# Two-part down weights in a mixture-of-experts stage, with gathers one block further ahead

### Which function is being tuned?

```python
    top_p, top_i = lax.top_k(eprob, TOP_K)
    top_p = top_p / jnp.sum(top_p, axis=-1, keepdims=True)
    w_local = jnp.sum(jax.nn.one_hot(top_i, EXPERTS_PER_GROUP, dtype=f32) * top_p[..., None], axis=1)
    gates = (g_onehot[:, :, None] * w_local[:, None, :]).reshape(T, N_EXPERTS) * p_group
    y = jnp.zeros_like(t)
    for e in range(N_EXPERTS):
        hid = jax.nn.silu(t @ w_gate[e]) * (t @ w_up[e])
        y = y + gates[:, e:e + 1] * (hid @ w_down[e])
```

### What was edited?

- Down: hidden rows (hT) and down weights (mdraw) are split into high and low parts, and twelve one-pass matmuls take the place of four float32 ones. ACT writes the high weights (mdhi, one buffer, 128x2048), DVE the low ones (mdlo) and the low hidden rows (hTlo).
- Gathers: three are issued ahead, and gather(b+3) stands before the wait for block b's copies.
- Router: loops over small slices become single operations on wider tiles; the index matmuls read float32r one-hots that two operations write; the transposes of the logits come ahead of the second group of row transposes.
- Final combine: ACT scales the first row, DVE adds the scaled second one, and TensorE only transposes.

```diff
 # TensorE
     def pe_expert_down(pe, b):
-        pe.wait_ge(ht_copied, b + 1)
-        pe.wait_ge(m_draw[b % 3], 16 * (b // 3 + 1))
+        pe.wait_ge(ht_low, b + 1)
+        pe.wait_ge(d_lo, b + 1)
...
         for half in range(2):
+            out = ps[2 + half][:].rearrange("p (n c) -> p n c", n=4)
             for j in range(2):
-                ins = nc.tensor.matmul(ps[2 + half][:].rearrange("p (n c) -> p n c", n=4), hT[b % 2][:, j, :],
-                                       mdraw[b % 3][:, 4 * half:4 * half + 4, j, :], start=j == 0, stop=j == 1)
+                w_hi, w_lo = (w[:, 4 * half:4 * half + 4, j, :] for w in (mdhi, mdlo))
+                nc.tensor.matmul(out, hTlo[b % 2][:, j, :], w_hi, start=j == 0, stop=False)
+                nc.tensor.matmul(out, hT[b % 2][:, j, :], w_lo, start=False, stop=False)
+                ins = nc.tensor.matmul(out, hT[b % 2][:, j, :], w_hi, start=False, stop=j == 1)
...
         for q in range(QT):
-            pe.wait_ge(y_in[q], 16)
+            pe.wait_ge(y_whole, q + 1)
...
-                    for w in range(2):
-                        ins = nc.tensor.matmul(ps[4 * (q % 2) + half][:, m % 4 * P:m % 4 * P + P],
-                                               yab[q][:, w, m * P:(m + 1) * P], diag[:, w, q, :], start=w == 0,
-                                               stop=w == 1)
+                    ins = nc.tensor.transpose(ps[4 * (q % 2) + half][:, m % 4 * P:m % 4 * P + P],
+                                              yab[q][:, 0, m * P:(m + 1) * P], ident)
...
         for k in range(2 * QT):
-            ins = nc.tensor.matmul(ps[7][:, 256:256 + N_BLOCK], rtb[:, k * P:(k + 1) * P],
-                                   rtb[:, 1024 + N_BLOCK * k:1024 + N_BLOCK * (k + 1)], start=k == 0,
-                                   stop=k == 2 * QT - 1)
+            ins = nc.tensor.matmul(ps[1][:, 320:321 + N_BLOCK], row_hot[:, k // QT, k % QT, :],
+                                   blk_hot[:, k // QT, k % QT, :], start=k == 0, stop=k == 2 * QT - 1)
 # ACT, end of the loop over blocks (after the copy of block b - 1's output), and the final combine
+            if b < N_BLOCK:
+                if b == 0:
+                    act.wait_ge(dyn_ready, 1)
+                act.wait_ge(m_draw[b % 3], 16 * (b // 3 + 1))
+                nc.scalar.activation(mdhi[:], mdraw[b % 3][:], ACT.Copy).then_inc(d_hi, 1)
+        for q in range(QT):
+            act.wait_ge(y_in[q], 16)
+            nc.scalar.activation(yab[q][:, 0, :], yab[q][:, 0, :], ACT.Copy, scale=rtc[:, 416 + q:417 + q]
+                                 ).then_inc(y_scaled, 1)
 # DVE, in the loop over blocks: before the tokens of b + 1, and after the copy of block b - 1's output
+            if b >= 1:
+                dve.wait_ge(ht_copied, b)
+                nc.vector.tensor_tensor(hTlo[(b - 1) % 2][:].rearrange("p n c -> p (n c)"),
+                                        ps[6][:, (b - 1) % 2 * 256:(b - 1) % 2 * 256 + 256],
+                                        hT[(b - 1) % 2][:].bitcast(F32).rearrange("p n c -> p (n c)"), ALU.subtract
+                                        ).then_inc(ht_low, 1)
...
+            if b < N_BLOCK:
+                dve.wait_ge(d_hi, b + 1)
+                nc.vector.tensor_tensor(mdlo[:], mdraw[b % 3][:], mdhi[:].bitcast(F32), ALU.subtract).then_inc(d_lo, 1)
+        def whole(q):
+            dve.wait_ge(y_scaled, q + 1)
+            nc.vector.scalar_tensor_tensor(out=yab[q][:, 0, :], in0=yab[q][:, 1, :], scalar=rtc[:, 420 + q:421 + q],
+                                           in1=yab[q][:, 0, :], op0=ALU.mult, op1=ALU.add).then_inc(y_whole, 1)
 # DVE, router: ranks of the experts (other loops over slices are folded alike)
-        for j in range(4):
-            pj = es[:, :, j:j + 1]
-            do(nc.vector.tensor_tensor(tmp, bc(pj, [P, QT, 4]), es, ALU.is_gt))
-            do(nc.vector.tensor_tensor(rank, rank, tmp, ALU.add))
-            if j < 3:
-                n = 3 - j
-                do(nc.vector.tensor_tensor(tmp[:, :, 0:n], bc(pj, [P, QT, n]), es[:, :, j + 1:4], ALU.is_equal))
-                do(nc.vector.tensor_tensor(rank[:, :, j + 1:4], rank[:, :, j + 1:4], tmp[:, :, 0:n], ALU.add))
+        own.link(nc.vector.tensor_tensor(t3[0], bc(es.unsqueeze(2), cube), bc(es.unsqueeze(3), cube), ALU.is_gt))
+        do(nc.vector.tensor_tensor(t3[1], bc(es.unsqueeze(2), cube), bc(es.unsqueeze(3), cube), ALU.is_equal))
+        do(nc.vector.tensor_tensor(t3[1], t3[1], lower, ALU.mult))
+        do(nc.vector.tensor_tensor(t3[0], t3[0], t3[1], ALU.add))
+        do(nc.vector.tensor_reduce(rank.unsqueeze(3), t3[0], AX_X, ALU.add))
...
-        for w in range(2):
-            for q in range(QT):
-                k = w * QT + q
-                nc.vector.tensor_scalar(rtb[:, k * P:(k + 1) * P], iota, at_[:, w, 0, q:q + 1], None, ALU.is_equal
-                                        ).then_inc(onehot_ready, 1)
-                nc.vector.tensor_scalar(rtb[:, 1024 + N_BLOCK * k:1024 + N_BLOCK * (k + 1)], iota[:, 0:N_BLOCK],
-                                        at_[:, w, 1, q:q + 1], token[:, w, q:q + 1], ALU.is_equal, ALU.mult
-                                        ).then_inc(onehot_ready, 1)
+        nc.vector.tensor_tensor(row_hot[:], bc(iota.unsqueeze(1).unsqueeze(1), hot),
+                                bc(at_[:, :, 0, :].unsqueeze(3), hot), ALU.is_equal).then_inc(onehot_ready, 1)
...
+        do(nc.vector.tensor_tensor(blk_hot[:], bc(iota[:, 0:N_BLOCK + 1].unsqueeze(1).unsqueeze(1), hot),
+                                   bc(at_[:, :, 1, :].unsqueeze(3), hot), ALU.is_equal))
+        nc.vector.tensor_tensor(blk_hot[:], blk_hot[:].bitcast(F32), bc(token.unsqueeze(3), hot), ALU.mult
+                                ).then_inc(onehot_ready, 1)
 # the queue that loads the down weights of block b
-                sp.wait_ge(down_done, b - 2)
+                sp.wait_ge(d_lo, b - 2)
 # GpSimd
-        gather(0)
-        gather(1)
+        for b in range(3):
+            gather(b)
         for b in range(N_BLOCK):
-            if b + 2 < N_BLOCK:
-                gather(b + 2)
+            if b + 3 < N_BLOCK:
+                gather(b + 3)
             pool.wait_ge(y_act, b + 1)
```

More of the change, by code:

```diff
@@ L257, in program @@
     hb = [sb(f"hb{k}", 0, at=w_base + (64 + k) * KB, shape=[P, 2, P]) for k in range(2)]
-    hT = [sb(f"hT{k}", 0, at=w_base + (66 + k) * KB, shape=[P, 2, P]) for k in range(2)]
+    hT = [sb(f"hT{k}", 0, F32R, at=w_base + (66 + k) * KB, shape=[P, 2, P]) for k in range(2)]
+    hTlo = [sb(f"hTlo{k}", 0, F32R, at=w_base + (68 + k) * KB, shape=[P, 2, P]) for k in range(2)]
+    mdhi = sb("mdhi", 0, F32R, at=at(0), shape=[P, KT, 2, P])
+    mdlo = sb("mdlo", 0, F32R, at=at(84), shape=[P, KT, 2, P])
     tn8 = sb("tn8", 0, at=at(56), shape=[P, KT, T])
@@ L272, in program @@
     rtb = sb("rtb", 2048, at=at(0))
-    diag = sb("diag", 0, at=at(88), shape=[P, 2, QT, P])
     rtc = sb("rtc", 576, at=at(92))
+    row_hot = sb("row_hot", 0, F32R, at=at(0), shape=[P, 2, QT, P])
+    blk_hot = sb("blk_hot", 0, F32R, at=at(4), shape=[P, 2, QT, N_BLOCK + 1])
     gidx = sb("gidx", N_BLOCK, I32, at=at(94.25))
@@ L318, in program @@
     m_dyn = sem("m_dyn")
-    idx_ready, dyn_ready, diag_ready = sem("idx_ready"), sem("dyn_ready"), sem("diag_ready")
+    d_hi, d_lo, ht_low = sem("d_hi"), sem("d_lo"), sem("ht_low")
+    m_lower, y_scaled, y_whole = sem("m_lower"), sem("y_scaled"), sem("y_whole")
+    idx_ready, dyn_ready = sem("idx_ready"), sem("dyn_ready")
     local_names = [
@@ L1459, in pe_second @@
         pe.wait_ge(tri_ready, 1)
-        nc.tensor.matmul(ps[7][:, 0:P], c("ones"), rtc[:, 256:384], start=True, stop=True).then_inc(iota_ps, 1)
+        nc.tensor.matmul(ps[1][:, 0:P], c("ones"), rtc[:, 256:384], start=True, stop=True).then_inc(iota_ps, 1)
         pe_x_block(pe, B2, G2_ROUTER, 0, 0, 2, None, ver2 + 1)
@@ L1465, in rows @@
                 pe.wait_ge(rows_sb, 2 * (q - 1))
-            elif q == 1:
-                pe.wait_ge(onehot_ready, 1)
             for m in range(KT):
@@ L1472, in pe_second @@
         rows(0)
-        rows(1)
         pe.wait_ge(S["aux_used"], 1)
@@ L1478, in pe_second @@
         ins.then_inc(S["aux_ready"], 1)
+        rows(1)
         rows(2)
@@ L1481, in pe_second @@
         pe.wait_ge(sel_ready, 1)
[L1482 to L1485, removed]
+        nc.tensor.matmul(ps[1][:, 128:196], rtc[:, 256:384], rtb[:, 1344:1412], start=True, stop=True)
+        nc.tensor.matmul(ps[1][:, 196:264], c("ones"), rtb[:, 1344:1412], start=True, stop=True).then_inc(rank_ps, 1)
+        pe.wait_ge(onehot_ready, 3)
         for k in range(2 * QT):
-            ins = nc.tensor.matmul(ps[7][:, 256:256 + N_BLOCK], rtb[:, k * P:(k + 1) * P],
-                                   rtb[:, 1024 + N_BLOCK * k:1024 + N_BLOCK * (k + 1)], start=k == 0,
-                                   stop=k == 2 * QT - 1)
```

(73 more changed lines are left out.)

### What did one profiled run look like?

How to read it: one execution, slowest core, us unless ns; L and a number is a source line. 1 busy time by engine, 2 the same in 40 slices (tenths; PEclk the granted TensorE clock), 3 DMA queues, 4 the chain that set the end, 5 groups by cost and what they waited for, 6 DMA issues and landing times.

```text
span 3680.6 us, 39432 instructions
## 1 busy us (share of the span) xinstructions
PE 3139.2 (85%) x13590; PEld 2469.1 (67%) x13590; DVE 1789.4 (49%) x2917; ACT 1209.6 (33%) x1823; POOL 1212.4 (33%) x607
## 2 busy tenths in 40 slices
PE   6999898788899979999898779899967975577777
PEld 5888586566688757888586467688736854455555
DVE  4431535576444133421645665444144988745443
ACT  3331324453333223321325452433132122223342
POOL 3444224312344424444224213244412217311221
PEclk9999889998899989999889899899978875588899
DMA  3332212103223312332221113223304620026674
GB/s 123 94 105 92 94 55 74 32 30 109 63 97 97 102 58 86 97 103 91 95 63 44 38 45 110 69 95 99 102 31 114 143 63 1 6 101 226 238 261 163
DMA packets 121884, 341.37 MB, mean 93 GB/s; under 512 B 13472, under 2 KB 49696, under 8 KB 119200
## 3 DMA queue, kind: packets, MB, share of 16 engines
q1 hardware_dynamic: 112336, 322.47, 27.6%
q0 software_dynamic: 6624, 8.41, 0.7%
q10 hardware_dynamic: 2800, 8.91, 0.6%
HBM read 330.30 MB, written 25.17 MB: 97 GB/s over the span
## 4 chain that ended last, share of the span: by engine, by line
PE 73%; DVE 15%; DMA 4%; issue 3%; ACT 3%; POOL 1%; DVEq 0%; ACTq 0%; POOLq 0%; SPq 0%
PE ps L386 18%; PE ps L387 18%; PE ps L389 17%; PE ps L421 4%; DMA xg<-x_rows,gidx 3%; PE ps L1553 3%; PE ps L1414 2%; PE ps L463 1%; PE ps L652 1%; PE ps L1525 1%; DVE xlo L602 1%; DVE rs L1813 1%; PE ps L618 1%; PE ps L747 1%; PE ps L889 1%
## 5 line engine op out<-in xcount | busy, mean ns | idle before, releaser
L2165 POOL TENSOR_TENSOR wlo<-raw,whi 128x1024 fp32r<-128x1024 f32 (+1 forms) x368 | 959.7, 2608 | 1898.0 <-ACT whi L478 1898.0
L386 PE MATMUL ps<-xlo,whi 128*128 128x512 f32 x1888 | 780.7, 413 | 128.5 <-DVEq L567 49.2
L387 PE MATMUL ps<-xhi,wlo 128*128 128x512 f32 x1888 | 769.0, 407 | 0.0
L478 ACT ACTIVATE whi<-raw 128x1024 fp32r<-128x1024 f32 (+1 forms) x368 | 409.6, 1113 | 976.5 <-PE ps L389 931.0
L386 PEld LDWEIGHTS ps<-xlo,whi 128*128 128x128 f32 x1888 | 374.8, 199 | 240.6 <-issue 94.2
L389 PE MATMUL ps<-xhi,whi 128*128 128x512 f32 x1888 | 473.1, 393 | 0.0
L387 PEld LDWEIGHTS ps<-xhi,wlo 128*128 128x128 f32 x1888 | 376.4, 199 | 76.5
L389 PEld LDWEIGHTS ps<-xhi,whi 128*128 128x128 f32 x1888 | 359.9, 191 | 76.2
L557 DVE SCALAR_TENSOR_TENSOR xa<-ps,xa 128x512 f32 x56 | 38.7, 692 | 545.4 <-PE ps L389 545.4
L386 PE MATMUL ps<-hlo,whi 128*128 128x512 f32 x704 | 275.9, 392 | 10.0 <-DVE hlo L542 10.0
L387 PE MATMUL ps<-hhi,wlo 128*128 128x512 f32 x704 | 275.4, 391 | 0.0
(11 more groups left out here) (485 smaller groups left out, 5102.4 us busy)
## 6 DMA issues: line engine op xcount, KB each, us to landing
raw<-in_gu SPq DMA_DIRECT2D x176, 512.0 KB, 3.5
raw<-in_mix SPq DMA_DIRECT2D x96, 512.0 KB, 3.6
mraw<-in_w SPq DMA_DIRECT2D x23, 2048.0 KB, 9.4
raw<-in_dn SPq DMA_DIRECT2D x64, 704.0 KB, 4.1
mdraw<-in_w SPq DMA_DIRECT2D x23, 1024.0 KB
raw<-in_w SPq DMA_DIRECT2D x32, 512.0 KB, 3.7
vb<-gla_values SPq DMA_DIRECT2D x64, 256.0 KB, 5.8
gate_rows<-tails SPq DMA_DIRECT2D x32, 256.0 KB, 4.2
```

Source lines behind the costliest of these rows:

```text
L386: nc.tensor.matmul(out, whi[:, slot, cols], rlo, start=first and t == 0, stop=False)
L387: nc.tensor.matmul(out, wlo[:, slot, cols], rhi, start=False, stop=False)
L478: nc.scalar.activation(whi[:, s, 0:n], raw[:, r, 0:n], ACT.Copy).then_inc(hi_done, 1)
L2165: nc.gpsimd.tensor_tensor(wlo[:, s, 0:n], raw[:, r, 0:n], whi[:, s, 0:n].bitcast(F32), ALU.subtract).then_inc(w_ready, 1)
```

### How fast was the old version?

| what | value |
|---|---|
| time, median of 3 runs | 3682.72 us (3676.03 to 3684.94) |
| the profiled execution: its own time, its span | 3682.8 us, 3680.6 us |
| busy over the span | PE 85%, DVE 49%, ACT 33%, GpSimd 33% |
| chain that ended last, over the span | PE 73%, DVE 15%, DMA 4%, "DMA xg<-x_rows,gidx" 3%, "PE ps L1553" 3% |
| granted TensorE clock, mean | 0.9 of full speed |

### What was expected?

The split loop through ACT and DVE was to bound the expert blocks: 14.2 us a period, +7 us over 21 periods, last block +4, router -6, combine -5, sum 0: 3683 us, range 3664 to 3706.

### Faster or slower?

Change in run time: +0.7%.

The changed kernel took 3707.09 us (median of 4 runs, 3705.07 to 3708.69) against 3681.72 us before in the same comparison: 1.007 times the time, 95% interval 1.0053 to 1.0088. It is slower by 25 us, and its time lies just above the predicted range of 3664 to 3706.

What follows compares the result with a forecast made beforehand.

Steps and rivals of the forecast that it cites:

- The loop: Expert blocks: the down-weight splits close a serial loop through ACT and DVE, 13.5 us with a 2.8 us down product.
- The down product at the fallen clock: Expert blocks: TensorE idles some 3.8 us, the clock falls after about half of the waits, adding 0.7 us on average.
- the term of 0.7: Expert blocks: average lengthening of the down product by the low clock, 0.7 us, making the period 14.2 us.
- the 2.8: Expert blocks: the down product as twelve passes of 0.23 us at full clock, 2.8 us.
- where I had 7: Expert blocks: a period of 14.2 us for 13.86, +7 us over 21 periods.
- a clock that never falls: Expert blocks: the other way, no drop of the clock at all, gives 3668 us; faster had chance 0.3.
- the strongest way to slower: Expert blocks: clock low at most down products, 15.2 us a period, 3710 us; slower had chance 0.27.
- the other terms of my sum (+4, -6, -5): Last block's split in series +4 us, router with fewer DVE steps -6, final combine as a pipeline -5.
- the old share: Expert blocks: the clock falls after about half of TensorE's waits, as in the kernel before.
- Router, combine and last block: Outside the repeating blocks: router -6 us, final combine from 16.8 to about 12.5 us (-5), last block's split about +4.
- my estimate of 11.7 us of transfers a period: Forecast for the down product put back: 4.2 MB a block, by 262 GB/s at share 0.75, sets the period.

### Why was the prediction wrong?

The main cause of the slower time is the split of the down weights. ACT must write 128x2048 high parts and DVE 128x2048 low parts for each block, and with one buffer for the high part both can start only when the previous down product is done. With the down product alone put back to four float32 matmuls, and earlier gathers, router and combine left as changed, the kernel took 3591.98 us: the split costs about 112 us (1.007 less 0.9765 of the kernel before's 3680 us), and the remainder of the change would have won 87 us.

- **The loop (right).** I forecast that the wait for the gather would go, and that a new loop would close through the output copy, high weights, low weights, the next block's low halves, the products and the low hidden rows, at 10.7 us beside the down product. The chain shows these steps in this order, 10.33 us, and TensorE idle for 3.8 and 3.4 us in turn before the down product (forecast 3.8). With the high weights double-buffered and written before the wait, ACT's 1.9 us left the chain and the time fell to 3650.37 us: the order on ACT and DVE sets the period.
- **The down product at the fallen clock (the step that failed).** I took the clock to fall about as often as in the kernel before, where 10 of 20 down products behind a wait had passes at the low clock, and added 0.7 us on average to 2.8. It fell in every down product from the second to the 21st: they took 5.5 and 4.6 us in turn, most passes spaced 0.43 us, the spacing at 1.2 GHz, for the 0.23 us of the full clock, 2.4 GHz. From the first down product (3346.71) to the 21st (3652.95) are 20 periods of 15.31 us; less 10.33 that leaves 4.98 us for the down product, where I had 3.5. At the full clock it takes 3.04 us, so the term of 0.7 measured 1.9, and the 2.8 was 0.2 short. With the one shorter period that follows, 21 periods are 15.14 us on average for 13.86 before: 27 us more, where I had 7. Filling 2.7 us of TensorE's idle time with float32 matmuls that nobody reads brought the granted clock from 0.84 to 1.00, the down product to 3.04 us, the period to 13.37 us and the time to 3669.91 us: the low clock is worth some 36 us, more than the 25 us by which the change is slower. That is close to the 3668 us that I gave for a clock that never falls. The case that I named as the strongest way to slower, 15.2 us a period, is the one that came; but I priced it wrongly, since with the other terms of my sum (+4, -6, -5) it makes 3704 us and not 3710.
- **Why half was the wrong share (in part open).** In the kernel before TensorE waited 62.4 us over 23 blocks for gathered tokens, 2.7 us each, and the clock of the stretch was 0.92. I saw that the wait would grow to 3.8 us and carried the old share over. That the idle time causes the fall is shown by the filler; what share to expect of a given wait is not, since the length alone doesn't order the runs: 3.8 and 3.4 us of waiting went with 0.84, 2.7 us with 0.92, but 1.6 to 2.0 us, with the high weights made early, with 0.90. Nor does it order the waits of one run: in the kernel before, a wait of 3.62 us left the clock at full speed, and one of 2.31 us did not. The Trainium skill's page "TensorE: Matmul & The Clock Gate", in "HAM oscillation — how this bites in real kernels", describes a loop whose waits between bursts lower the clock again in each pass, there with waits for transfers; this trace agrees, with waits for ACT and DVE (0.84 with them, 1.00 with them filled).
- **Router, combine and last block (right).** With the shorter router the first gather left at 3317.82 us for 3324.23, 6.4 us earlier (forecast 6). With the combine as a pipeline it is 25.5 us from the last output copy to the end for 29.6, 4.1 less (forecast 5). With the last block's split in series it is 8.18 us from the second-last to the last down product for 4.67, 3.5 more (forecast 4).
- **What I didn't ask.** The gathers seem to be the part that wins. Without the splits TensorE alone is the chain, at the full clock and 10.2 us a period against 13.86 before; over 21 periods that is 77 of the 87 us. No run has the earlier gathers as its only change, so their share is read from the chain and not shown alone. With the splits, putting the gathers back gave 3699.24 us, no loss to be told from zero: the split took the whole of their gain.

### What carries over to other kernels?

Before one-pass matmuls replace float32 ones, count what the splits cost the engines that make them and where in the loop they stand: here 0.4 us of TensorE at the full clock (3.44 to 3.04) was bought with 1.9 us of ACT and 2.3 us of DVE in series. When a change moves a wait on TensorE and makes it longer, price the work behind the wait at the low clock first, and take the full clock as the lucky case. A part that gains should be timed without the other parts of the change: the earlier gathers alone were hidden by the loop that came with them.

### What did the runs show of the hardware?

More work made TensorE faster: three matmuls a period that nobody reads kept the clock at 1.00 over 285 us. The fall can come behind the gap, while TensorE is at work. With the high weights made early and an idle time of 1.9 us, one down product began with passes 0.23 us apart and went over to 0.43 in its middle, as the chain shows:

```profile
3500.96 0.23 PE ps L1556
3501.19 0.29 PE ps L1557
3501.49 0.43 PE ps L1558
```

The length of a wait doesn't tell alone whether the clock falls. These are two waits for gathered tokens in the kernel before (in brackets: idle, and what ended it):

```profile
3452.68 1.97 PE L1525 MATMUL ps<-con,xg 128*128 128x128 f32 x8 [2.31 <-DMA xg<-x_rows,gidx]
3454.43 4.37 PE L1553 MATMUL ps<-mdraw,hT 128*128 128x512 f32 x8
...
3570.53 1.09 PE L1525 MATMUL ps<-con,xg 128*128 128x128 f32 x8 [3.62 <-DMA xg<-x_rows,gidx]
3571.47 3.60 PE L1553 MATMUL ps<-mdraw,hT 128*128 128x512 f32 x8
```

Behind the shorter one the transposes and the down product ran at the low clock at first (0.50 in 3453.0 to 3454.5 us), behind the longer one at the full clock (1.00 in 3567 to 3575 us).

In the kernel with the float32 down product and the earlier gathers the transfers moved 349 GB/s at a busy share of 0.98. The rate of the kernel before, 262 GB/s at a share of 0.75, thus came close when scaled up to a share of 1, 349 GB/s. What was wrong in my estimate of 11.7 us of transfers a period was the bytes: 3.5 MB moved, and I had 4.2.
